# A mixture-of-experts step: the sample rows' sums as four quarters side by side, and whole gate and up loads up to expert 30

## The edit

It has four parts. The sample tile's sum of an expert becomes one unit in one bank: four products of 256 columns, each on its own 32 columns of the array, with the same numbers read as plain float32 and not as `fp32r`; the sample rows of `h` are held in that form (four quarters of 256 columns on 4 x 32 partitions) from before the first expert until the last sum, so one addition of 128 x 256 takes the place of two of 32 x 512, and copies lay them out before and turn them back at the end. There are five units for each expert instead of six. Gate and up are loaded whole for experts 8 to 30 instead of 8 to 21, and TensorE then waits for both matrices before it begins the expert. In the last rounds two sums stand ahead of the down product of expert 30 on TensorE, and VectorE's work is put in another order.

```diff
@@ -526,7 +526,7 @@
             load_piece(sp, slot, PLACE[slot].index(place), e)
         AHEAD = 5
-        WHOLE_GU, WHOLE_D = range(8, 22), range(3, NE - 1)
+        WHOLE_GU, WHOLE_D = range(8, NE - 1), range(3, NE - 1)
         WHOLE = [x.rearrange("e p k n -> e p (k n)") for x in (WGU[0], WD, WGU[1])]
         def load_whole(sp, k, e):
@@ -562,11 +562,15 @@
             return 0 if isinstance(J, int) and J == NE - 1 else 2
-        UNITS = ((0, None), (1, None), (TP, 0), (2, None), (3, None), (TP, 1))
+        UNITS = (0, 1, TP, 2, 3)
         NU = len(UNITS)
-        def unit_banks(u):
-            t, half = UNITS[u]
-            return (4 + 2 * (t % 2), 2) if half is None else (1, 1)
+        UNIT_BANK = {0: 4, 1: 6, TP: 1, 2: 4, 3: 6}
+        FREED_BY = (-1, 0, -2, 1, 2)
+        SUMMED_BY = (0, 3, 6, 8, 10)
+        def in_quarters(q):
+            return h[NS * q:NS * (q + 1), TP, 0:256]
         def last_banks(t):
             return (6, 4, 2, 0, 0)[t]
@@ -574,6 +578,11 @@
         def parts_of(J):
             return (yk[J % 2], ST[:, J % 2, :]) if isinstance(J, int) else (yko, STO[:, :])
+        def full_parts_of(J):
+            y, to = parts_of(J)
+            return y[:].bitcast(F32), to.bitcast(F32)
         def tail_bank(t):
@@ -2301,31 +2310,44 @@
                 if part:
                     last.then_inc(S["d_done"], 1)
+            def sample_quarters(bank, y, to, start, stop):
+                for q in range(4):
+                    last = mm(ps[NS * q:NS * (q + 1), bank, 0:256], to[:, SEQ:N], y[:, q * 256:(q + 1) * 256], start, stop, True)
+                return last
             def combine(J, u):
-                t, half_ = UNITS[u]
-                r, (b, n_) = rows(t), unit_banks(u)
+                t = UNITS[u]
                 if u == 0:
                     pe.wait_ge(S["st_ok"], J * 2 + 2)
                     pe.wait_ge(S["lo_ok"], J + 1)
-                if not isinstance(J, int) or J or u >= 3:
-                    pe.wait_ge(S["hadd"], J * NU + (u - 2))
+                if not isinstance(J, int) or J or FREED_BY[u] > 0:
+                    pe.wait_ge(S["hadd"], J * NU + FREED_BY[u])
                 if u == 0 and not isinstance(J, int):
                     pe.sem_inc(S["passed"], 1)
-                for k in range(n_):
-                    c0 = (k if half_ is None else half_) * 512
-                    last = mm(ps[0:r, b + k, :], parts_of(J)[1][:, t * P:t * P + r], parts_of(J)[0][:, c0:c0 + 512], True, True)
+                if t == TP:
+                    last = sample_quarters(1, *full_parts_of(J), True, True)
+                else:
+                    y, to = parts_of(J)
+                    for k in range(2):
+                        last = mm(ps[:, UNIT_BANK[t] + k, :], to[:, t * P:(t + 1) * P], y[:, k * 512:(k + 1) * 512], True, True)
                 last.then_inc(S["comb"], 1)
             def combine_two(J, t, halves=range(2)):
-                r, b = rows(t), last_banks(t)
+                b = last_banks(t)
+                if t == TP:
+                    last = sample_quarters(b, *full_parts_of(J), J == NE - 2, J == NE - 1)
+                    if J == NE - 1:
+                        last.then_inc(S["fin"], 1)
+                    return
                 for half in halves:
-                    last = mm(ps[0:r, b + half, :], ST[:, two(J), t * P:t * P + r],
+                    last = mm(ps[:, b + half, :], ST[:, two(J), t * P:(t + 1) * P],
                               yk[two(J)][:, half * 512:(half + 1) * 512], J == NE - 2, J == NE - 1)
                 if J == NE - 1 and half:
-                    last.then_inc(*((S["comb"], 3) if t < TP else (S["fin"], 1)))
+                    last.then_inc(S["comb"], SUMMED_BY[t + 1] - SUMMED_BY[t])
             rows_T(0)
             project(TP, 0)
@@ -2354,10 +2376,9 @@
                     slot_sums(1, hotV, RV, 7, 2 * MAXOV)
                 if J >= 2:
                     combine(J - 2, 3)
-                    combine(J - 2, 4)
                 hidden_T(J)
                 if J >= 2:
-                    combine(J - 2, 5)
+                    combine(J - 2, 4)
                 if J == 2:
                     nov = overflow_jobs(pe)
             L = NE - 1
@@ -2367,12 +2388,11 @@
                 combine(L - 2, u)
             gate_up(L, 2)
             gate_up(L, 3)
-            down(L - 1, 0)
             combine(L - 2, 3)
             combine(L - 2, 4)
+            down(L - 1, 0)
             hidden_T(L)
             down(L - 1, 1)
-            combine(L - 2, 5)
             down(L, 0)
             down(L, 1)
             pe.wait_ge(S["lo_ok"], L)
@@ -3508,16 +3528,19 @@
                         last.then_inc(S["f_hpT"], 1)
                 last.then_inc(S["lo_ok"], 1)
-            def add(J, u, n=1):
-                t, half = UNITS[u]
-                r, (b, n_) = rows(t), unit_banks(u)
+            def add(J, u):
+                t = UNITS[u]
                 dve.wait_ge(S["comb"], J * NU + (u + 1))
-                if half is None:
-                    TTn(h[0:r, t, :], h[0:r, t, :], both(b, r), ALU.add).then_inc(S["hadd"], 1)
+                if t == TP:
+                    part = h[:, TP, 0:256]
+                    TTn(part, part, ps[:, UNIT_BANK[TP], 0:256], ALU.add).then_inc(S["hadd"], 1)
                 else:
-                    part = h[0:r, t, half * 512:(half + 1) * 512]
-                    TTn(part, part, ps[0:r, b, :], ALU.add).then_inc(S["hadd"], n)
+                    TTn(h[:, t, :], h[:, t, :], both(UNIT_BANK[t]), ALU.add).then_inc(S["hadd"], 1)
+            dve.wait_ge(S["hn_wr"], 1)
+            for q in range(1, 4):
+                last = V.tensor_copy(in_quarters(q), h[0:NS, TP, q * 256:(q + 1) * 256])
+            chain(last)
             x_columns(0)
             all_slots()
             job_table()
@@ -3533,12 +3556,11 @@
                     spots(J - 1)
                 if J >= 2:
                     add(J - 2, 3)
+                h_columns(J)
+                if J >= 2:
                     add(J - 2, 4)
-                h_columns(J)
                 if J:
                     low_rows(J - 1)
-                if J >= 2:
-                    add(J - 2, 5)
                 if J == 0:
                     dve.wait_ge(S["db_ps"], 1)
                     dl = dline[:].rearrange("p k n -> p (k n)")
@@ -3552,25 +3574,30 @@
             L = NE - 1
             for u in range(3):
                 add(L - 2, u)
+            spots(L - 1)
+            add(L - 2, 3)
             times_up(L)
-            spots(L - 1)
+            add(L - 2, 4)
             h_columns(L)
-            add(L - 2, 3)
-            add(L - 2, 4)
             low_rows(L - 1)
-            add(L - 2, 5)
             spots(L)
             low_rows(L)
             def last_add(t, done, n):
-                r = rows(t)
-                TTn(h[0:r, t, :], h[0:r, t, :], both(last_banks(t), r), ALU.add).then_inc(done, n)
+                TTn(h[:, t, :], h[:, t, :], both(last_banks(t)), ALU.add).then_inc(done, n)
+            def last_sample_rows():
+                chain(TTn(hq[:], h[:, TP, 0:256], ps[:, last_banks(TP), 0:256], ALU.add))
+                for q in range(4):
+                    last = V.tensor_copy(h[0:NS, TP, q * 256:(q + 1) * 256], hq[NS * q:NS * (q + 1), :])
+                last.then_inc(S["fin"], 1)
             def sums_first():
                 for t in range(TP):
-                    dve.wait_ge(S["comb"], (L - 1) * NU + 3 * (t + 1))
-                    last_add(t, S["hadd"], 3)
+                    dve.wait_ge(S["comb"], (L - 1) * NU + SUMMED_BY[t + 1])
+                    last_add(t, S["hadd"], SUMMED_BY[t + 1] - SUMMED_BY[t])
             def zeros_last():
                 dve.wait_ge(S["hadd"], (nov + NE) * NU)
@@ -3624,7 +3651,7 @@
             columns(2)
             sum_of("gt2", gt2[:], g22, gt1[:], ALU.subtract)
             dve.wait_ge(S["fin"], TT)
-            last_add(TP, S["fin"], 1)
+            last_sample_rows()
             columns(3)
             sum_of("gs3", gs3[:], h11, h21, ALU.subtract)
             sum_of("gs1", gs1[:], h21, h22, ALU.add)
@@ -3674,7 +3701,6 @@
                 gate((r, 0), 4 + r, bpg[:, 0:512])
             for q in range(4):
                 V.tensor_copy(rnq[NS * q:NS * (q + 1), :], rn[0:NS, TP:TT])
-                V.tensor_copy(hq[NS * q:NS * (q + 1), :], h[0:NS, TP, q * 256:(q + 1) * 256])
             out_of((0, 0))
             out_of((1, 0))
             for r in range(2):
```

## The computation

```python
hn = rms_norm(h, norm_ffn_l)
h = h + moe_ffn(hn.reshape(-1, D_MODEL), *moe_w).reshape(h.shape)
# inside moe_ffn, for each expert e and the rows routed to it:
#   (silu(xe @ w_g[e]) * (xe @ w_u[e])) @ w_d[e], weighted and added to those rows
gate = jax.nn.sigmoid((rms_norm(h, norm_ple_l) @ w_pg_l).astype(jnp.float32) + b_pg_l.astype(jnp.float32))
return h + (gate * (p @ w_ple_l).astype(jnp.float32)).astype(h.dtype)
```

## Where the time went without the edit

| | |
|---|---|
| median of 3 runs | 907.23 us |
| the profiled execution's own span | 905.7 us |
| PE busy | 888.5 us (98%) |
| DVE busy | 656.8 us (73%) |
| DMA, mean over the span | 290 GB/s |
| granted TensorE clock | 9 tenths or more in every slice |

### Profiler output for the unedited kernel

The page is one execution under the profiler, slowest core; times in us unless marked ns, Lnnn a source line. Parts: engine busy times, 40 slices in busy tenths (PEclk is TensorE's granted clock), DMA queues, the critical chain, the costliest instruction groups (busy, mean ns, idle before and its releaser), DMA issues.

```text
span 905.7 us, 11854 instructions
## 1 busy us (share of the span) xinstructions
PE 888.5 (98%) x4539; PEld 464.1 (51%) x4539; DVE 656.8 (73%) x1290; ACT 204.3 (23%) x475; POOL 70.1 (8%) x72
## 2 busy tenths in 40 slices
PE   8999999999999999999999999999999999999998
PEld 7866998776544446444333433334434333333544
DVE  6568986668767764565867768678687686757895
ACT  4122231018645204411111111111111111111411
POOL 4021061000000000110000000000000000000000
PEclk9999999999999999999999999999999999999999
DMA  9752835530008776899999999999999999999502
GB/s 302 221 200 71 248 98 173 185 123 1 1 1 194 287 268 228 314 380 422 416 428 426 425 424 427 425 424 425 427 420 423 420 422 421 420 423 379 215 24 76
DMA packets 70269, 262.83 MB, mean 290 GB/s; under 512 B 11882, under 2 KB 38006, under 8 KB 53412
## 3 DMA queue, kind: packets, MB, share of 16 engines
q1 hardware_dynamic: 64864, 250.73, 70.9%
q0 software_dynamic: 4080, 8.93, 2.9%
q10 hardware_dynamic: 1268, 2.40, 0.7%
HBM read 254.95 MB, written 13.08 MB: 296 GB/s over the span
## 4 chain that ended last, share of the span: by engine, by line
PE 82%; DMA 9%; DVE 4%; SPq 3%; ACT 1%; issue 1%; POOLq 0%; DVEq 0%; ACTq 0%
PE ps L1451 75%; DMA w<-in_w_exp_down 4%; DMA w<-in_w_exp_up 4%; SPq L522 3%; PE ps L1946 2%; PE ps L2233 1%; PE ps L1475 1%; DMA h<-in_x_prompt 1%; PE ps L2274 1%; DMA xg<-hn_rows,sidx 1%; PE ps L1486 0%; PE ps L1949 0%; PE ps L1749 0%; PE ps L1639 0%; DVE probs L3098 0%
## 5 line engine op out<-in xcount | busy, mean ns | idle before, releaser
L1451 PE MATMUL ps<-w,xe 128*64 128x512 f32 x1024 | 228.1, 596 | 3.6 <-DMA w<-in_w_exp_up 3.5
L3516 DVE TENSOR_TENSOR h<-h,ps 128x1024 f32<-128x1024 f32 x120 | 143.2, 1215 | 104.6 <-PE ps L1451 104.5
L1451 PEld LDWEIGHTS ps<-w,xe 128*64 128x64 f32 x1024 | 70.1, 137 | 142.8 <-issue 134.1
L1451 PE MATMUL ps<-w,hT 128*64 128x512 f32 x504 | 115.4, 599 | 2.0 <-DMA w<-in_w_exp_down 2.0
L1451 PE MATMUL ps<-yk,ST 128*128 128x512 f32 (+1 forms) x320 | 105.2, 431 | 0.1
L1392 ACT ACTIVATE sg<-ps 64x256 f32<-64x256 f32 x64 | 24.1, 377 | 245.0 <-PE ps L1451 244.6
L984 POOL DMA_INDIRECT xg<-hn_rows,sidx x32 | 31.9, 998 | 611.7 <-PE ps L2233 375.3
L1451 PEld LDWEIGHTS ps<-yk,ST 128*128 128x128 f32 (+1 forms) x320 | 48.5, 174 | 56.3 <-issue 27.2
L1403 ACT ACTIVATE yk<-ps 64x512 fp32r<-64x512 f32 x64 | 38.0, 593 | 148.2 <-PE ps L1451 147.4
L1451 PEld LDWEIGHTS ps<-w,hT 128*64 128x64 f32 x504 | 33.3, 136 | 69.2 <-issue 69.0
L1451 PE MATMUL ps<-xT,wring 128*128 128x272 f32 x192 | 54.0, 408 | 0.0
(11 more groups left out here) (478 smaller groups left out, 1216.1 us busy)
## 6 DMA issues: line engine op xcount, KB each, us to landing
w<-in_w_exp_down SPq DMA_DIRECT2D x27, 2048.0 KB, 28.2
w<-in_w_exp_gate SPq DMA_DIRECT2D x32, 1024.0 KB, 30.3
w<-in_w_exp_up SPq DMA_DIRECT2D x32, 1024.0 KB, 31.1
w<-in_w_exp_gate SPq DMA_DIRECT2D x14, 2048.0 KB, 17.4
w<-in_w_exp_up SPq DMA_DIRECT2D x14, 2048.0 KB, 22.4
w<-in_w_exp_down SPq DMA_DIRECT2D x9, 1024.0 KB, 12.1
wring<-in_w_in SPq DMA_DIRECT2D x12, 512.0 KB, 6.8
h<-in_x_prompt SPq DMA_DIRECT2D x8, 512.0 KB, 6.0
```

The source lines that it names most:

```text
L1451: return nc.tensor.matmul(out, l, r, start=start, stop=stop, skip_group_check=skip)
L3516: TTn(h[0:r, t, :], h[0:r, t, :], both(b, r), ALU.add).then_inc(S["hadd"], 1)
```

## Expected

The prediction took TensorE and the weight stream together as the bound across the experts. Gains of 0.7 us up to the last down product and 0.3 us in the tail led to 906.1 us, range 903.6 to 908.6.

## Timing with the edit

The kernel needs nearly the same time, 0.24% more.

The changed kernel took 907.39 us (median of 20 runs, 905.91 to 909.68); the kernel before took 905.19 us in its 20 runs of the same comparison (903.82 to 908.48). The ratio is 1.0024, 95% interval 1.0015 to 1.0033: slower by 2.2 us. Two of the three runs of before that were known at the prediction (907.38 and 907.23 us; the third took 904.5) lay in the upper part of its spread, so the median of three, 907.23, was 2 us above the median of 20.

A forecast was written before the change was run, and what follows sets the result against it.

The forecast's parts named there:

- its own terms, 0.7 and 0.3 us: Gains forecast up to the last expert's down product (0.7 us) and in the stretch after it (0.3 us).
- the stage and its limit: Across the experts, TensorE and the weight stream bind together; DMA engines are full from slice 20 on, at 420 to 428 GB/s.
- 1% more from whole pieces: Late experts: if piece size explains the 1% in rate, expert 30's gate and up land 1.5 us earlier, at 807.0.
- both halves must be there: Expert 30's 7.1 us of products wait for both halves, ending at 814.1; counter-case: full 3.5 us stall, about 909.5 us.
- making the sum at expert 30: From expert 30's landing at 807.0, the last down product was put at about 834.7 instead of 835.42: 0.7 us gained.
- the price of the units: Each expert: two plain units at most 0.8 us, the quartered product about 0.5; 0.2 to 0.3 us less per expert.
- the last rounds' new order: Sums ahead of expert 30's down product: they hide nothing more once the wait for its matrix is gone.
- the tail: After the last down product: four sample products (1.6) become two quartered ones (1.0), VectorE gets small copies; 0.3 us gained.

## Looking back

### Why the prediction was wrong

The forecast was 906.1 us against the 907.23 then known, a gain of about 1 us (its own terms, 0.7 and 0.3 us, add up to 906.2); measured was a loss of 2.2 us (907.39 against 905.19, ratio 1.0024, interval 1.0015 to 1.0033). That 907.39 stands so near the forecast, and inside its range of 903.6 to 908.6, is luck: the base known then was the median of three runs, 2 us above the median of 20. As a difference the forecast was off by 3.3 us, and it had the wrong sign.

**The main cause of the measured outcome.** Gate and up matrices that come whole for the last experts. When only experts 27 to 30 were put back to halves in the changed kernel, it took 905.77 us against 905.7 of before, ratio 0.9999 (0.9988 to 1.0011). TensorE catches up with the weight stream near expert 27, before and after. With halves it starts an expert on the first half while the second is on its way; with whole pieces it stands still until all 4 MB are there. In the changed kernel's trace that is one wait of 2.77 us ahead of expert 28, and behind it TensorE has no idle time up to the last down product. The mechanism is read from the traces; the price is that of the timed runs. With the units changed but whole pieces only up to expert 21, the kernel took 905.79 us, no clear difference from before (1.0007, 0.9993 to 1.002). With the whole pieces alone on the kernel before it took 906.14 us (1.0014, 1.0001 to 1.0027). The second factor is the new units, which lengthen a round. Their price alone is not clear of noise, and whether the two parts make each other dearer isn't shown: the two ratios alone add up to 1.0021, and both together measured 1.0024. The traces suggest that longer rounds are paid out of waits while the pieces are halves.

**Right: the stage and its limit.** That the DMA stream was full and limited the late experts held: 420 to 428 GB/s from slice 21 to 36, and with halves a round longer by 0.1 us made no clear difference to the time (905.79 against 905.08 us).

**Right as a rate, wrong as a gain: 1% more from whole pieces.** Over slices 30 to 36 the mean went from 421.3 to 424.6 GB/s, 0.8%. With whole pieces alone, expert 30's matrices were there 422.5 us after the first expert's start, 1.5 us sooner than before's 424.0, as forecast. With the changed units on top they landed at 423.3, 0.7 us sooner only. The mechanism that the forecast named (both halves must be there) was the right one and was even priced, at 3.5 us; it was applied at the wrong expert.

**The step that failed: making the sum at expert 30.** The forecast took expert 30's landing for the event that everything hangs on, and assumed that TensorE would be there in time, with the rows of before. But the wait of the changed kernel came two experts sooner, at 28 (2.77 us). Counted from the first expert's start, the forecast put the last down product at 450.2 us (834.7 less 384.55), and it stood at 452.2. Of these 2.0 us, 0.8 are the landing of expert 30's matrices (422.5 forecast, 423.3 measured), 0.6 are TensorE, which took them up only at 423.9, and 0.6 are the last rounds, 28.3 us from there to the last down product against 27.7. The 1.69 us that this trace lost to the clock behind the wait matter little: without them TensorE would have stood before expert 30's landing at 423.3, so they cost about 0.6 at most. Nor are they the general cause: with the last rounds in their old order there was the same wait (2.62 us) without a fall of the clock, and 907.26 us; and the runs of the changed kernel with a granted clock of 1.000 throughout had a median of 907.28.

**The step that was mis-sized: the price of the units.** The forecast had 0.2 to 0.3 us less per expert for the sums in five units instead of six; it came to 0.12 us more, a round of 14.13 instead of 14.01 us, 3.5 us over 29 rounds. The quartered product was put at 0.5 and measured 0.57 us alone; made twice in a row, the second one cost 0.43. The Trainium skill, FP8 and Floating Point Precision, section TensorE Precision Notes, says that true float32 makes four passes through the array. By that an estimate for four products of 256 columns that run at once, at 2.4 GHz, is 4 x 256 / 2.4 = 427 ns; the second product's 0.43 us agrees. What was taken away was overrated more: two plain halves were put at up to 0.8 us, by the 0.40 of one that stands alone between two other kinds of product. But the half that stood in a run of its own kind cost only 0.23 us (0.87 against 0.64 for the group with and without it), and of the 0.40 of the lone one 0.18 came back, as the two prompt units near it no longer stand together: 0.57 and 0.65 us instead of 1.04. Putting these two together again, with the quartered product as the lone one, gave nothing back (907.17 us, round 14.13): the two transposes ahead of it then took 0.32 us to the next start instead of 0.14.

**Right: the last rounds' new order is worth nothing.** With the old order put back alone the changed kernel took 907.26 instead of 907.39 us, and no wait stood at expert 30's down product in either trace.

**Missed, small: the tail.** Forecast as 0.3 us gained; from the last down product to the end it took 70.5 instead of 70.3 us. The last expert's sample sums got shorter by themselves (1.33 to 1.00 us from start to next start), but the gate products ahead of them went from 3.03 to 3.53 and the transposes behind from 0.88 to 0.99. Neither trace shows a wait of TensorE in this stretch, so nothing shows that the five instructions by which VectorE now adds and copies the sample rows back held it up.

**What stays open.** In the changed kernel, the matrices of expert 28 were there 393.9 us into the stage, as before, while with the whole pieces alone it was 392.7, at the same stream rate (422 GB/s over that stretch in both). The up matrix was also issued later in the changed kernel, 356.0 us into the stage against 355.1, as longer rounds free a slot later; no run separates this from the rest. The Trainium skill, DMA: Bandwidth & Descriptors, section "Why a DMA increments its semaphore by 16 and not by 1", says that the engines of one transfer finish independently and only the full count means that all has landed. A slower engine would then hold up a piece while bytes of the next already move. That is a guess: no run here looked at one DMA engine. Open too is what makes the runs with whole pieces alone slower than their one trace.

### What to carry to other kernels

Where an engine catches up with its weight stream, the size of the piece that it waits for sets how long it stands: large pieces for the stretch in which the stream is ahead, small ones for the last rounds. In this case that mix took away a loss of 2.2 us; it won nothing against the kernel before. Sum the time at the first wait that the changed rows would create, not at the one that the old rows show last. And price a short product from the start of one group to the start of the next, in the company in which it stands: the same plain product cost 0.23 us in a run of its kind and 0.40 us alone.

### What the runs showed of the hardware

- After a stop of TensorE of 2 to 3 us the granted clock fell in some traces and not in others: after 2.77 us in the changed kernel (1.69 us lost) and after 2.63 with its units in another order (1.69 us lost), but not after 2.62 us at the same place with the old last rounds. The kernel before kept 1.00 over its 2.04 us; a stop of 2.04 us ahead of the first expert was followed by a fall in the trace with halves for experts 27 to 30 (1.4 us lost), and one of 2.02 us at that place, with the units in another order, was not.
- With gate and up in 1 MB pieces the load ran at 421.3 GB/s (slices 30 to 36 before), with 2 MB pieces at 424.6 in the same slices after; most of the queue's instructions took 2 to 7 us each to issue with the former once some 30 us of loads were outstanding, and 0.33 to 0.43 us with the latter. With whole pieces the time from issue to landing of an up or down matrix then grew to 38 us, where it had stayed at 30 to 34.
